# Another order of ScalarE's and VectorE's steps around the experts' product, in a two-layer diffusion trunk

## What was changed

Only the order of steps within ScalarE's and VectorE's lists is changed. Layer 0: VectorE forms the product ahead of the low part 7 (pair 1 of the next expert) instead of behind it, and ScalarE copies the turned h ahead of high part 9 instead of behind it. Layer 1: ScalarE copies up ahead of the high parts 7 and 8, and VectorE copies its third of up ahead of low part 7; the product still stands behind the low parts 7 and 8. Also in layer 1, ScalarE makes the next expert's high parts 0 and 1 ahead of the copies of y, which until now came first. The last expert of a layer has no parts 6 and 7.

```diff
@@ ScalarE, expert, layer 1 @@
-                    for p in steps(7, 9, is_last):
-                        high(e, p, is_last)
                     act.wait_ge(used.sem, e * USES + used.n(layer, use(5) + 1))
                     for b in (0, 2):
                         n = cols[b].stop - cols[b].start
                         nc.scalar.activation(up_c[:, cols[b]], ps[:, 3 + b, 0:n], ACT.Copy).then_inc(up_a.sem, 1)
-                    high(e, 9, is_last)
+                    for p in steps(7, 10, is_last):
+                        high(e, p, is_last)
                     for half, (f0, f1) in enumerate(((0, 8), (8, FT))):
                         act.wait_ge(h2_v.sem, e * 2 + h2_v.n(layer, half + 1))
                         nc.scalar.activation(hsplit[:, f0:f1, 0, :], h2[:, f0:f1, :], ACT.Copy).then_inc(hs_a.sem, 1)
                     for p in range(10, USES):
                         high(e, p, is_last)
+                    if not is_last:
+                        high(e + 1, 0)
+                        high(e + 1, 1)
                     act.wait_ge(used.sem, e * USES + used.n(layer, use(USES - 1, is_last) + 1))
...
@@ ScalarE, expert, layer 0 @@
-                    for p in steps(6, 10, is_last):
+                    for p in steps(6, 9, is_last):
                         high(e, p, is_last)
                     for b in range(3):
                         act.wait_ge(htm.sem, e * 3 + htm.n(layer, b + 1))
...
-                    for p in range(10, USES):
+                    for p in range(9, USES):
                         high(e, p, is_last)
-                if not is_last:
-                    high(e + 1, 0)
-                    high(e + 1, 1)
+                    if not is_last:
+                        high(e + 1, 0)
+                        high(e + 1, 1)
@@ VectorE, expert @@
-                for p in steps(2, 8, is_last):
+                for p in steps(2, 7, is_last):
                     low(e, p, is_last)
                 dve.wait_ge(used.sem, e * USES + used.n(layer, use(5) + 1))
                 if folded(layer):
                     nc.vector.tensor_copy(up_c[:, cols[1]], ps[:, 4, :]).then_inc(up_v.sem, 1)
-                    low(e, 8, is_last)
+                    for p in steps(7, 9, is_last):
+                        low(e, p, is_last)
                     dve.wait_ge(sil_a.sem, e * 2 + sil_a.n(layer, 2))
...
                         nc.vector.tensor_tensor(sg[0:rows_e, cols[b]], sg[0:rows_e, cols[b]], ps[0:rows_e, 3 + b, 0:n],
                                                 ALU.mult).then_inc(h_v.sem, 1)
-                    low(e, 8, is_last)
+                    for p in steps(7, 9, is_last):
+                        low(e, p, is_last)
```

## The program it belongs to

```python
def _expert_choice_ffn(h, router, w_gate, w_up, w_down):
    ...
    aff = jax.nn.softmax(jnp.einsum('btd,de->bte', h, router).astype(jnp.float32), axis=-1)
    top_w, top_i = lax.top_k(jnp.swapaxes(aff, 1, 2), cap)
    xe = h[bidx, top_i]
    a = jnp.einsum('becd,edf->becf', xe, w_gate)
    u = jnp.einsum('becd,edf->becf', xe, w_up)
    y = jnp.einsum('becf,efd->becd', jax.nn.silu(a) * u, w_down) * top_w[..., None].astype(h.dtype)
    return jnp.zeros_like(h).at[bidx, top_i].add(y)
```

## Where the time went without the edit

| | |
|---|---|
| time, median of 3 runs | 3901.55 us (3899.71 to 3906.54) |
| the profiled execution's own time, and its span | 3915.78 us, 3914.0 us |
| TensorE matmul busy | 3239.1 us, 83% |
| VectorE busy | 2296.5 us, 59% |
| ScalarE busy | 1742.8 us, 45% |
| low parts of gate and up on VectorE, 256 | 781.4 us busy, 3086 ns each |
| high parts of gate and up on ScalarE, 256 | 643.0 us busy, 2551 ns each |
| low parts of down on VectorE, 256 | 404.0 us busy, mean 1619 ns |
| 1180 to 1980 us (layer 0's experts) | TensorE busy 736.83 us, VectorE 608.83 us, DMA share 0.87, 326 GB/s |
| 3035 to 3860 us (layer 1's experts) | TensorE busy 663.85 us, VectorE 647.25 us, DMA share 0.87, 329 GB/s |

### One profiled run, no edit

The page is one execution under the profiler, slowest core; times in us unless marked ns, Lnnn a source line. Parts: engine busy times, 40 slices in busy tenths (PEclk is TensorE's granted clock), DMA queues, the critical chain, the costliest instruction groups (busy, mean ns, idle before and its releaser), DMA issues.

```text
span 3914.0 us, 59293 instructions
## 1 busy us (share of the span) xinstructions
PE 3239.1 (83%) x24115; PEld 2335.5 (60%) x24115; DVE 2296.5 (59%) x2989; ACT 1742.8 (45%) x2289; POOL 359.9 (9%) x100
## 2 busy tenths in 40 slices
PE   6899977766859998989988999787658588888887
PEld 1465767655436666666642566677554466666666
DVE  0140564677247777777741043555782678788887
ACT  1111531223136777767740114422231477777776
POOL 0000000000011112111100000000000122222122
PEclk9999977856979999999999999888558788888888
DMA  7310000001167988889865110000002589898996
GB/s 248 111 49 32 1 1 3 3 2 45 41 238 286 354 333 322 327 322 353 323 244 204 44 54 1 1 3 3 2 33 113 224 327 343 330 347 341 346 347 252
DMA packets 180704, 680.24 MB, mean 174 GB/s; under 512 B 15435, under 2 KB 25759, under 8 KB 180383
## 3 DMA queue, kind: packets, MB, share of 16 engines
q1 hardware_dynamic: 166088, 637.81, 42.9%
q0 software_dynamic: 6144, 20.98, 2.3%
q10 hardware_dynamic: 8283, 18.67, 1.2%
HBM read 656.44 MB, written 20.97 MB: 173 GB/s over the span
## 4 chain that ended last, share of the span: by engine, by line
PE 65%; DVE 14%; DMA 8%; ACT 6%; issue 6%; ACTq 1%; SPq 0%; POOL 0%; DVEq 0%; PEldq 0%
PE ps L1835 14%; PE ps L718 13%; PE ps L1865 11%; PE ps L1290 5%; DMA gu<-in_moe_w_gate 4%; PE ps L1635 4%; PE ps L657 3%; PE ps L1873 2%; PE ps L973 2%; ACT hi L1947 2%; DMA arena<-in_w_mod 2%; DMA gu<-in_moe_w_up 2%; DVE gu_lo L2096 2%; PE ps L951 1%; PE ps L964 1%
## 5 line engine op out<-in xcount | busy, mean ns | idle before, releaser
L2096 DVE TENSOR_TENSOR gu_lo<-gu,hi 128x2816 fp32r<-128x2816 f32 x256 | 781.4, 3086 | 327.7 <-ACT hi L1947 289.5
L1947 ACT ACTIVATE hi<-gu 128x2816 fp32r<-128x2816 f32 x256 | 643.0, 2551 | 192.4 <-DMA gu<-in_moe_w_up 147.7
L1835 PE MATMUL ps<-hi,xsplit 128*96 128x512 f32 (+3 forms) x2304 | 602.3, 410 | 73.7 <-ACT hi L1947 53.0
L1835 PEld LDWEIGHTS ps<-hi,xsplit 128*96 128x96 f32 (+1 forms) x2304 | 425.3, 190 | 198.6 <-ACT hi L1947 63.7
L718 PE MATMUL ps<-arena 128*128 128x512 f32 (+2 forms) x1536 | 503.4, 488 | 7.3 <-PE ps L718 4.5
L2096 DVE TENSOR_TENSOR down_lo<-down,hi 128x1024 fp32r<-128x1024 f32 (+1 forms) x256 | 404.0, 1619 | 64.0 <-ACT hi L1947 64.0
L1835 PE MATMUL ps<-gu_lo,xsplit 128*96 128x512 f32 (+3 forms) x1536 | 400.9, 399 | 40.8 <-DVE gu_lo L2096 40.8
L1947 ACT ACTIVATE hi<-down 128x1024 fp32r<-128x1024 f32 (+1 forms) x256 | 347.5, 1375 | 177.8 <-PE ps L1865 127.5
L718 PEld LDWEIGHTS ps<-arena 128*128 128x128 f32 x1536 | 289.7, 190 | 212.5 <-issue 187.2
L1835 PEld LDWEIGHTS ps<-gu_lo,xsplit 128*96 128x96 f32 (+1 forms) x1536 | 280.2, 188 | 134.4 <-DVE gu_lo L2096 70.9
L2176 POOL DMA_INDIRECT arena<-xn_rows,row_of x32 | 53.2, 1662 | 2158.0 <-DVE row_of L2087 2153.4
(11 more groups left out here) (290 smaller groups left out, 4453.3 us busy)
## 6 DMA issues: line engine op xcount, KB each, us to landing
gu<-in_moe_w_gate SPq DMA_DIRECT2D x256, 704.0 KB, 13.6
gu<-in_moe_w_up SPq DMA_DIRECT2D x256, 704.0 KB, 5.2
down<-in_moe_w_down SPq DMA_DIRECT2D x64, 2048.0 KB, 13.2
arena<-in_w_mod SPq DMA_DIRECT2D x24, 2048.0 KB, 8.1
down<-in_moe_w_down SPq DMA_DIRECT2D x32, 1536.0 KB, 17.3
arena<-in_w_in SPq DMA_DIRECT2D x6, 2048.0 KB, 8.0
arena<-in_w_out SPq DMA_DIRECT2D x4, 2048.0 KB, 10.2
arena<-in_w_in SPq DMA_DIRECT2D x4, 1536.0 KB, 6.8
```

Source lines behind the costliest of these rows:

```text
L1835: ins = nc.tensor.matmul(ps[0:lhs.shape[1], 3 * m + b, 0:n], lhsT=lhs, rhs=w[:, c0 + 512 * b:c0 + 512 * b + n], start=(row == 0 and stage ...
L1947: nc.scalar.activation(hi_part(p, is_last), whole(p), ACT.Copy).then_inc(hi_a.sem, 1)
L2096: nc.vector.tensor_tensor(lo_part(p), whole(p), hi_part(p, is_last).bitcast(F32), ALU.subtract) \
```

## Measured

The kernel now needs 1.3% less time.

The changed kernel takes 3849.12 us, median of 4 runs (3846.59 to 3849.32), against 3900.63 us (3893.87 to 3906.54, 4 runs) for the kernel before beside it: a ratio of 0.9866, 95% interval 0.9851 to 0.9881, or 51.5 us less.

A forecast was written before the change was run, and what follows sets the result against it. What counts is which engine another waits for. Layer 0 gains 15 x 3.4 = 51 us, layer 1's effects nearly cancel, 15 x 0.3 = 5 us: 3901.6 - 51 - 5 = 3846 us, 8 times in 10 between 3818 and 3882 us.

The forecast's parts named there:

- The 0.6 us taken off for the loads: Layer 0: ScalarE already waits 2.18 us for a load, so about 4 us an expert was counted as 3.4 us.
- a later end of down: Layer 1: product behind two low parts, down begins 3.6 us later, paced by VectorE's low parts; end moves about 4.6 us.
- the wait of 2.97 us: Layer 1: wait for the next expert's first high part, 2.97 us, goes as that part no longer follows y's copies.
- The way to the other side: Layer 1's later product costs 69 us in full, layer 0 gives 51 us: about 3920 us; slower by over 0.2%: 0.05.

## Review

### Why the prediction was right, and where a size was off

The prediction was 3846 us (3818 to 3882), faster with chance 0.90; measured were 3849.12 us against 3900.63 us.

**Main cause: in layer 0 VectorE no longer makes a low part ahead of the silu-up product.** The prediction's step was: TensorE waits for the product, while the low part that stood before it (pair 1 of the next expert, 3.09 us) is needed only later, so nothing is paid for putting it behind. Right. TensorE's wait ahead of the turning of h went from 48.4 us to 0.8 us in layer 0, and with only the product's place in layer 0 changed the kernel took 3855.66 us against 3898.56 us, 42.9 us less, where the whole change gave 51.5 us.

The size was a little high: 3.4 us an expert (4 us, less 0.6 us for the loads), where 42.9 / 15 = 2.9 us came. Means over 14 experts, from four traces with the old order of layer 0 and four with the new, show the terms, which add up to 3.1 us:

| layer 0, us an expert | old order | new order |
|---|---|---|
| TensorE from the expert's first matmuls to the turning of h, without the wait for the product | 29.41 | 29.36 |
| the wait for the product | 2.83 | 0.00 |
| turning of h | 1.73 | 1.07 |
| from there to down's first matmul | 4.62 | 5.06, of which 1.14 a new wait |
| down | 15.41 | 15.46 |

- The term that was missed is the new wait: down's first matmul stands 1.14 us (17.1 us, 15 times) behind the low part of the turned h, which VectorE makes only after a low part of down (2.28 us). The prediction had said that ScalarE's earlier copies of the turned h would keep down fed. That step failed: with them and without them the kernel took 3855.91 and 3855.66 us, and down's first matmul waited 1.1 us an expert in both.
- The 0.6 us taken off for the loads did not come: the first row is unchanged, although the DMA share of layer 0's stage rose from 0.88 to 0.94. ScalarE's wait for the load of pair 1 stayed in the experts shown (2.18 us before, 2.12 us after), and the product, which does not need that load, now goes ahead of it.
- The matmuls behind the wait were less slowed, as predicted: 0.7 us in the turning and 0.7 us after it.

**Layer 1: two effects that nearly cancel.** The change has two parts there. The "up part": ScalarE copies up ahead of the high parts of the next expert's pair 1 and of down's first pair, and VectorE copies its third of up ahead of the low part of pair 1, with the product still behind two low parts. The "y part": ScalarE makes the next expert's first two high parts ahead of the copies of the output y. The prediction set a later end of down, 4.6 us an expert, against the wait of 2.97 us that the y part removes and the slower matmuls behind it, and kept 5 us in all. Right in kind and, as far as it can be read, in sum: layer 1's stage went from 853.0 us to 843.6 us, and the kernel with both layers' parts took 3849.12 us, that with layer 0's alone 3855.91 us (the intervals of their ratios overlap, so this gain is small and not clear of the noise). Each of the two sizes was too small. TensorE's means over 14 experts, us:

| layer 1 | before | changed kernel | y part alone | up part alone |
|---|---|---|---|---|
| from the turning of up to the end of down | 15.55 | 21.30 | 15.48 | 20.43 |
| from there to the next expert's first matmuls (part 0) | 3.61 | 0.58 | 0.57 | 3.61 |
| from part 0 to the turning of up | 32.74 | 29.20 | 31.18 | 33.92 |
| one expert | 51.91 | 51.08 | 47.23 | 57.96 |

- The end of down came 5.8 us later on the mean, 6.1 us in the expert shown (from 17.9 us to 24.0 us after the start of the matmuls of the next expert's first pair). There the product came 4.4 us later, 4.65 were predicted; down began 3.5 us later, 3.6 were predicted. What was missed is what TensorE does after its new wait of 2.74 us: the first three of down's groups of four matmuls took 2.05, 1.91 and 1.91 us instead of 1.08 us, ScalarE then waited 1.66 us for TensorE to free a buffer of high parts, and VectorE 0.86 us for that high part. So down was not paced by VectorE's low parts alone, as the prediction had it.
- The return was as much larger, 6.6 us: 3.0 us less wait ahead of part 0, and 3.5 us from part 0 to the turning of up, where TensorE waits less and its matmuls are less slowed. With only the high parts of the next expert put ahead of y's copies the kernel took 3833.42 us, 65.1 us less than before; with only the up part it took 3988.45 us, 89.9 us more.

These two do not add up to the 7 to 9 us that both together give. In stages: y's part is worth 853.0 - 781.7 = 71.3 us alone and 942.6 - 843.6 = 99.0 us on top of the up part. The difference lies in the stretch from part 0 to the turning of up, which the y part shortens by 1.6 us alone (32.74 to 31.18) and by 4.7 us on top of the up part (33.92 to 29.20). A reason may be in the loads: alone, the y part drives the DMA engines to a share of 0.98 (374 GB/s), where the kernel before is at 0.91 (344 GB/s) and the one with both parts at 0.92 (348 GB/s). That the loads cap it there is argued from these shares, not shown by a run of its own.

**The way to the other side** was priced as layer 1's later product costing 69 us with nothing taken back. As a cost it was real, and larger: 89.9 us alone. It did not decide the sign because the y part paid for it, as the forecast's sum had it. With the up part alone undone in the changed kernel, the time is 3787.48 us: 53 to 62 us better than the change as made. The larger share of the cost comes from ScalarE, which waits 4.0 us (6.9 us where the up part is in alone) for the last pair of gate and up ahead of the up copies, while the high part of pair 1, for which VectorE then waits 2.76 us, stands behind them; with VectorE's half of the up part alone the kernel took 3917.11 us, 21.9 us more than before.

### What to carry to other kernels

In a list that an engine works off strictly in order, a step belongs ahead of another if its consumer waits sooner, but not ahead of its own inputs: the product in layer 0 was ready and moved up for nothing, the up copies in layer 1 were not ready and turned ScalarE's useful time into a wait. A change made of several moves is best run move by move: 51.5 us of gain hid one move worth 43 us, one worth 65 us, and one that cost 90 us alone and 53 to 62 us beside the other two. A wait on TensorE can cost more than its own length: behind the new wait of 2.74 us, down took 12.8 us instead of 10.3 us (means of 14 experts).

### What the runs showed of the hardware

Idle times of TensorE of 2.7 to 3.9 us were followed in these traces by matmuls at the lower of its two clocks. In the changed kernel's layer 1, 15 of down's 16 waits (14 of 2.73 to 2.75 us, one of 3.85 us) were followed by a first group of four matmuls of 2.04 or 2.05 us; behind the sixteenth, also 2.73 us, it took 1.17 us. The stretch that begins right after one such wait (at 3321.84 us) has a granted clock of 0.50, which is 1.2 GHz; from 3284 us on, where the waits are 0.98 us and less, it is 1.00, 2.4 GHz. In layer 0, stretches of before and after around the turning of h show the same: 0.72 over 1510 to 1516 us, after the wait of 3.82 us, and 1.00 over 1484 to 1493 us, where no wait is longer than 1.20 us. The lines give the stretch and its length in us, the busy us of TensorE's matmuls, its weight loads, VectorE, ScalarE and GpSimd, then the granted clock, the DMA share and GB/s; the third is of before, the others of the changed kernel.

```profile
3322.00:3326.00 4.00, 4.00 (x10) 3.13 (x11) 4.00 (x2) 2.34 (x3) 0.00 (x0) 0.50 1.02 418
3284.00:3292.00 8.00, 6.16 (x29) 4.36 (x27) 7.83 (x6) 7.97 (x5) 0.00 (x0) 1.00 0.49 175
...
1510.00:1516.00 6.00, 5.95 (x27) 4.61 (x28) 6.00 (x7) 3.18 (x4) 0.00 (x0) 0.72 1.02 417
...
1484.00:1493.00 9.00, 7.49 (x41) 5.37 (x40) 9.00 (x10) 9.00 (x8) 0.00 (x0) 1.00 1.02 409
```

The Trainium skill, "TensorE: Matmul & The Clock Gate", section "HAM oscillation — how this bites in real kernels", tells of a matmul kernel that starts each of its bursts at the lower clock, behind waits for loads of about 3 to 5 us. The trace agrees in kind, with 1.91 us against 1.08 us for four matmuls, and shows it behind shorter waits too, of 2.74 us.

A second thing not expected: in four traces of kernels whose layer 0 is the same code as before its stage differs by 18 us (881.8 to 899.9 us), and in the four with VectorE's order changed by 6 us (841.0 to 847.4 us). Most of the 18 us lies in the wait for the product, 3.2 us an expert in the longest trace and 2.5 to 2.8 us in the others, and in the matmuls from there to down, 4.9 us against 4.4 to 4.6 us. What makes that wait differ is open.
